# Three expert-weight loads split between SyncE and GpSimd, with short transfers between them

## The chip, the cores and the metric

The kernel runs on one core of one Trainium2 chip. The metric is the device time of one execution in microseconds; the median of three runs of the kernel before is 1204.89 us (1203.92 to 1206.35).

## What is computed

The reference is a trunk of two residual layers on 256 tokens of width 1024, in float32. Layer 0 is a sliding-window attention and a dense SwiGLU. Layer 1 is a stick-breaking attention and a SwiGLU over 8 experts of which each token uses 2. A final RMSNorm follows. The change lies in the experts:

```python
def moe_swiglu(h, router, w_gate, w_up, w_down):
    t = h.reshape(B * S, D)
    top_vals, top_idx = lax.top_k((t @ router), TOP_K)
    gates = jax.nn.softmax(top_vals, axis=-1)
    combine = jnp.sum(jax.nn.one_hot(top_idx, N_EXPERTS) * gates[..., None], axis=1)
    out = jnp.zeros_like(t)
    for e in range(N_EXPERTS):
        out = out + combine[:, e:e + 1] * swiglu(t, w_gate[e], w_up[e], w_down[e])
```

`w_gate` and `w_up` are 8 x 1024 x 3584, `w_down` is 8 x 3584 x 1024: 352 MB of float32 weights, each of which is read once.

## The kernel before, in words

The first part (attention, dense SwiGLU, second attention, router) ends near 390 us. Then come the experts. They are taken one after the other, in an order that the device computes from the router's counts; one turn of this is an *item*, 0 to 7. Items 1, 3, 5 and 7 are light (up to 64 tokens), the others heavy (up to 96).

The weights of an item arrive in `LOADS` = 12 loads, m = 0 to 3 for gate, 4 to 7 for up, 8 to 11 for down. A whole load fills one of six *slots* in SBUF: 128 partitions, a row of 7168 floats (28,672 bytes) in each, 3584 KB together. With 12 loads an item and six slots, load m of item i uses slot m mod 6 and takes over from the load six places ahead of it. SyncE issues all of them, in order, in `expert_loads`: it waits until TensorE has used up the load that the slot held (`load_used`), and issues the transfer, which counts 16 on the slot's semaphore `load_full` when all of it has landed. Loads 6 to 20 of the whole sequence go out in halves (`HALVED`); the three that the change touches, m = 1 of items 2, 3 and 4, do not.

TensorE takes a load in `load`, which waits for `load_full` of the slot, and multiplies out of the slot: gate and up in `gate_or_up`, down in `expert_down`. The last item's down loads come in parts, with a signal for each. GpSimd has no work in the experts; it issues a few small transfers in the first 181 us and casts eight tiles of the second attention.

Two kinds of DMA queue matter below: q1 is the one that SyncE fills, q0 the one that GpSimd fills ("software_dynamic"). The core's 16 DMA engines work for all queues. q8 and q14 bring instructions.

The waits that decide when a slot is free and when it is full:

```python
load_used(sp, *load_before(m, i))
...
sp.dma_start(slot[:, here:SLOT], src[:, here:SLOT]).then_inc(arrived, 16)
```

Of the kernel before, what the change touches and what calls it, by code (L numbers as in the profile page):

```python
# [15 lines left out]
P = 128  # L16
SEQ, D = 256, 1024
TB = SEQ // P
DT = D // P
# [10 lines left out]
E, EDIM = 8, 3584  # L30
# [15 lines left out]
PAIRS = DT // 2  # L46
# [113 lines left out]
def slot_of(m, i):  # L160

    return FILL_ORDER[(min(i, E - 1) * LOADS + m if isinstance(i, int) else (E - 1) * LOADS + m) % SLOTS]
# [6 lines left out]
def parted(i):  # L169

    return not isinstance(i, int) or i >= E - 1
# [5 lines left out]
def halved(m, i):  # L177

    return isinstance(i, int) and i * LOADS + m in HALVED


def refilled_in_halves(m, i):

    return isinstance(i, int) and i * LOADS + m + SLOTS in HALVED


def load_before(m, i):

    if isinstance(i, int):
        i, m = divmod(i * LOADS + m - SLOTS, LOADS)  # L190
        return m, i
    if m >= SLOTS:
        return m - SLOTS, i
    return m + (LOADS - 1 - m) // SLOTS * SLOTS, i - 1


def landed(m, i, k):

    if k is None:
        return 16 * ((i * LOADS + m) // SLOTS + 1)  # L200
    uses = sum(slot_of(n, E - 1) == slot_of(m, E - 1) for n in range(LOADS))
    return k * (16 * uses) + 16 * (((E - 1) * LOADS + m) // SLOTS + 1 - uses)
# [263 lines left out]
def build(nc, a):  # L466

    ctx = ExitStack()
    with ctx:
        def sb(name, shape, dt=F32):  # L470
            return ctx.enter_context(nc.sbuf_tensor(name, shape, dt))

        def sem(name):
            return ctx.enter_context(nc.semaphore(name))
# [17 lines left out]
        slots = [sb(f"slot{n}", [P, SLOT])[:, :] for n in range(SLOTS)]  # L492
# [50 lines left out]
        route = sb("route", [P, 12, TB, E])  # L543
        picks = sb("picks", [P, 12, TB])
        crowd = sb("crowd", [P, 8])
        by_item = sb("by_item", [P, 2 * TB + 2, E])
        order_key = sb("order_key", [P, E])
        order_rank = sb("order_rank", [P, E])
        item_expert = sb("item_expert", [P, E], I32)
# [104 lines left out]
        loads_used = sem("loads_used")  # L654
        half_full = [sem(f"half_full{n}") for n in range(SLOTS)]
        halves_used = sem("halves_used")
        scattered = sem("scattered")
        hidden_ready = sem("hidden_ready")
        x_in_banks = sem("x_in_banks")
# [58 lines left out]
        order_ready = sem("order_ready")  # L718
# [45 lines left out]
        def load_used(eng, m, i):  # L764
            if m in LOAD_ENDS:
                full(eng, load_end(m, i), i)
            else:
                eng.wait_ge(loads_used, i * LOAD_COUNTED[-1] + LOAD_COUNTED[m])
# [91 lines left out]
        def _(sp):  # L860
# [80 lines left out]
            def expert_loads(e, i):  # L941
                for m in range(LOADS):
                    n = slot_of(m, i)
                    here = 0
                    if isinstance(i, int) and i * LOADS + m < SLOTS:
                        slot_clear(n)
                    elif halved(m, i):
                        sp.wait_ge(halves_used, i * LOADS + m - SLOTS + 1)
                        here = TILE
                    else:  # L950
                        load_used(sp, *load_before(m, i))
                    slot, arrived = slots[n], load_full[n]
                    if m < 2 * PAIRS:
                        kind, u = ("gate", "up")[m // PAIRS], m % PAIRS
                        src = a["moe_w_" + kind][0][bass.ds(e, 1), u * 2 * P:(u + 1) * 2 * P, :].rearrange(
                            "o (p r) f -> (o p) (r f)", r=2)
                        if here:
                            sp.dma_start(slot[:, 0:here], src[:, 0:here]).then_inc(half_full[n], 16)
                            load_used(sp, *load_before(m, i))
                        sp.dma_start(slot[:, here:SLOT], src[:, here:SLOT]).then_inc(arrived, 16)  # L960
                        continue
                    w = a["moe_w_down"][0][bass.ds(e, 1), :, :].rearrange("o (p r) d -> (o p) (r d)", p=P)
                    c0 = (m - 2 * PAIRS) * SLOT
                    if parted(i):
                        j = m - 2 * PAIRS
                        signals = [arrived] + [part_full[r] for r, (group, part) in LAST_PARTS.items() if group == j]
                        for first, last, signal in zip(LAST_CUTS[j], LAST_CUTS[j][1:], signals):
                            sp.dma_start(slot[:, first:last], w[:, c0 + first:c0 + last]).then_inc(signal, 16)
                        continue
                    if here:  # L970
                        sp.dma_start(slot[:, 0:here], w[:, c0:c0 + here]).then_inc(half_full[n], 16)
                        load_used(sp, *load_before(m, i))
                    sp.dma_start(slot[:, here:SLOT], w[:, c0 + here:c0 + SLOT]).then_inc(arrived, 16)
# [31 lines left out]
        @block.gpsimd  # L1005
        def _(pool):
            nc.gpsimd.memset(eps[:, :], EPS).then_inc(eps_set, 1)
            nc.gpsimd.memset(ones[:, :], 1.0).then_inc(ones_set, 1)
            pool.wait_ge(ones_set, 1)
            nc.gpsimd.affine_select(out=ident, in_=ones[:, :], compare_op=ALU.is_equal, fill=0.0, base=0, pattern=[[-1, P]],  # L1010
                                    channel_multiplier=1).then_inc(ident_set, 1)
            nc.gpsimd.memset(minus_ones, -1.0).then_inc(ones_set, 1)
            taken(pool, "bias rows")
            pool.dma_start(bias_dram.ap(), bias_rows).then_inc(rows_stored, 16)
            pool.wait_ge(raw_full[AT["q0"]], 16)
            pool.dma_start(other_rows[0:QKV_TILES, :], a["swa_b_qkv"][0].rearrange("(t p) -> t p", p=P)).then_inc(other_rows_loaded, 16)
            pool.dma_start(other_rows[QKV_TILES:OTHERS, :],
                           a["ffn_norm"].rearrange("l (t p) -> (l t) p", p=P)).then_inc(other_rows_loaded, 16)
            pool.dma_start(kv_bias[:, :], a["swa_b_qkv"][0:1, H * HD:].to_broadcast([P, 2 * KV * HD])).then_inc(kv_bias_loaded, 16)
            pool.dma_start(sinks[:, :], a["swa_sinks"].to_broadcast([P, H])).then_inc(sinks_loaded, 16)  # L1020
            pool.wait_ge(hankel_loaded, 16)
            for n in range(2):
                heads = slice(n * H // 2, (n + 1) * H // 2)
                nc.gpsimd.affine_select(out=bias_mask[:, heads, WINDOW:2 * WINDOW], in_=hankel[:, heads, :],
                                        compare_op=ALU.is_ge, fill=MASKED, base=1 - WINDOW,
                                        pattern=[[0, H // 2], [1, WINDOW]], channel_multiplier=1).then_inc(bias_ready, 1)
                nc.gpsimd.affine_select(out=bias_mask[:, heads, 0:WINDOW], in_=hankel[:, heads, :],  # L1027
                                        compare_op=ALU.is_gt, fill=MASKED, base=WINDOW - 1,
                                        pattern=[[0, H // 2], [-1, WINDOW]], channel_multiplier=-1).then_inc(bias_ready, 1)

            taken(pool, "columns")
            pool.wait_ge(masks_ready, 3)
            nc.gpsimd.memset(router, 0.0).then_inc(router_cleared, 1)
            pool.wait_ge(router_cleared, 1)
            pool.dma_start(router[:, :, 0:E], a["moe_router"][0].rearrange("(t p) e -> p t e", p=P)).then_inc(router_loaded, 16)
            pool.wait_ge(router_loaded, 16)
            nc.gpsimd.tensor_tensor(router[:, :, 0:E], router[:, :, 0:E],
                                    gains[3].unsqueeze(2).to_broadcast([P, DT, E]), ALU.mult).then_inc(router_ready, 1)

            for n in range(FT):  # L1040
                pool.wait_ge(fail_ready, n + 1)
                if n >= 2:
                    for half in range(2):
                        full(pool, ("z", n - 2, half))
                nc.gpsimd.tensor_copy(fail_high[n % 2], soft[n % 2]).then_inc(fail_high_ready, 1)  # L1045


        @block.scalar
# [897 lines left out]
        def _(pe):  # L1946
# [162 lines left out]
            for k in range(2):  # L2109
# [6 lines left out]
                n = 2 * KV * HD  # L2116
# [335 lines left out]
            def load(m, i, k):  # L2452

                n = slot_of(m, i)
                if halved(m, i):
                    pe.wait_ge(half_full[n], 16 * ((i * LOADS + m) // SLOTS))
                pe.wait_ge(load_full[n], landed(m, i, k))
                return slots[n]

# [161 lines left out]
```

## Time and profile before

| | us |
|---|---|
| median of three runs | 1204.89 |
| the profiled execution | 1205.94 |
| its span | 1204.1 |
| TensorE busy (share of the span) | 1181.5 (98%) |
| GpSimd busy | 18.2 (2%) |
| TensorE idle for a DMA of expert weights | 9.0 |
| HBM read | 416.86 MB |

The profiled execution is 1.05 us above the median, and 1.84 us lie outside its span. TensorE's busy share is high all along and the DMA engines' share is full from 370 us to near the end, so neither share alone says which of them sets the end. That is read from the few waits of TensorE late in the program, and from what the DMA engines do in the last 20 us.

### The profile page before, as it was taken

What the parts mean: (1) busy time and instruction counts of PE and PEld (TensorE: products, weight loads), DVE (VectorE), ACT (ScalarE), POOL (GpSimd) and SP (SyncE); (2) the same over time, 40 slices, a digit from 0 to 9 for tenths busy, and PEclk for the clock granted to TensorE, in tenths of its full rate; (3) what the DMA queues carried; (4) which work ended last, traced back from release to release, by engine and by line L of the source; (5) the groups of instructions that cost most, each with busy time, mean ns of one, the idle gap of its engine ahead of it and who ended that gap; (6) DMA issues with size and microseconds to landing.
All of it is one profiled execution on the core that took longest, in us unless ns stands there. A gap on an engine that the chain in (4) does not pass through costs nothing.

```text
span 1204.1 us, 20636 instructions
## 1 busy us (share of the span) xinstructions
PE 1181.5 (98%) x9328; PEld 616.9 (51%) x9328; DVE 388.4 (32%) x679; ACT 246.7 (20%) x363; POOL 18.2 (2%) x28
## 2 busy tenths in 40 slices
PE   9999999999999999999999999999999989999996
PEld 7878888889877433343333333433423333333332
DVE  6977666667775402012001201200210200021131
ACT  6675434354554010000010000001001000101101
POOL 3000000000010000000000000000000000000000
PEclk9999999999999999999999999999999999999999
DMA  9445665475548999999999999999999999999995
GB/s 320 154 140 175 194 193 185 130 244 175 178 173 350 424 425 410 403 418 434 427 434 428 428 434 427 430 431 428 430 430 430 429 429 433 427 430 430 429 421 221
DMA packets 64648, 419.27 MB, mean 348 GB/s; under 512 B 3222, under 2 KB 37376, under 8 KB 49840
## 3 DMA queue, kind: packets, MB, share of 16 engines
q1 hardware_dynamic: 64080, 417.17, 85.1%
q8 instruction: 74, 1.21, 0.4%
q10 hardware_dynamic: 272, 0.57, 0.2%
q0 software_dynamic: 208, 0.20, 0.1%
q14 instruction: 14, 0.11, 0.0%
HBM read 416.86 MB, written 1.06 MB: 347 GB/s over the span
## 4 chain that ended last, share of the span: by engine, by line
PE 84%; DMA 8%; DVE 3%; issue 2%; ACT 1%; POOL 1%; SPq 0%; POOLq 0%; DVEq 0%
PE bank L1948 84%; DMA slot<-in_moe_w_gate 4%; DMA slot<-in_moe_w_down 3%; DVE free_later L1533 1%; ACT free_later L1173 1%; DMA free_later<-bias_dram 1%; DMA bias_dram<-free_later 0%; DMA x<-in_x 0%; DVE low_area L804 0%; POOL split_area L1045 0%; PE bank L1991 0%; DVE misc L1543 0%; DVE free_later L835 0%; POOL free_later L1027 0%; PE bank L2187 0%
## 5 line engine op out<-in xcount | busy, mean ns | idle before, releaser
L1948 PE MATMUL bank<-slot,swa_area 128*32 128x448 f32 x5120 | 486.4, 540 | 3.9 <-DMA slot<-in_moe_w_gate 2.5
L1948 PEld LDWEIGHTS bank<-slot,swa_area 128*32 128x32 f32 x5120 | 174.7, 109 | 307.7 <-issue 304.3
L1948 PE MATMUL bank<-split_area 128*128 128x512 f32 (+1 forms) x1104 | 314.7, 360 | 1.1 <-DVE split_area L1432 0.8
L1948 PE MATMUL bank<-slot,misc 128*64 128x512 f32 (+2 forms) x1360 | 258.0, 598 | 6.3 <-DMA slot<-in_moe_w_down 6.3
L1948 PEld LDWEIGHTS bank<-split_area 128*128 128x128 f32 x1104 | 192.8, 189 | 31.9 <-issue 4.1
L1948 PEld LDWEIGHTS bank<-slot,misc 128*64 128x64 f32 (+1 forms) x1360 | 74.1, 128 | 184.2 <-issue 174.2
L1948 PE MATMUL bank<-split_area,low_area 128*128 128x256 f32 x544 | 144.4, 280 | 0.0
L804 DVE TENSOR_TENSOR low_area<-raw_area,split_area 128x2048 fp32r<-128x2048 f32 (+1 forms) x56 | 122.9, 2198 | 47.0 <-ACT split_area L782 47.0
L782 ACT CAST split_area<-raw_area 128x2048 fp32r<-128x2048 f32 (+1 forms) x59 | 107.8, 1835 | 72.5 <-PE bank L1948 69.8
L1948 PEld LDWEIGHTS bank<-split_area,low_area 128*128 128x128 f32 x544 | 103.0, 189 | 4.1
L1832 DVE COPY next_slots<-bank 96x3 f32<-96x3 f32 x8 | 1.2, 156 | 318.9 <-PE bank L1948 318.9
L1842 DVE SCALAR_TENSOR_TENSOR misc<-bank,slot_sum,misc 128x448 f32<-128x448 f32 x40 | 26.7, 667 | 164.2 <-issue 103.8
L1948 PE MATMUL bank<-low_area,split_area 128*128 128x512 f32 (+1 forms) x200 | 76.1, 381 | 0.0
L1313 ACT COPY after_slots<-bank 128x512 f32<-128x512 f32 x8 | 4.7, 586 | 319.8 <-PE bank L1948 319.8
L1307 ACT ACTIVATE misc<-bank 128x448 f32<-128x448 f32 x40 | 21.8, 544 | 224.9 <-PE bank L1948 224.9
L1299 ACT COPY swa_area<-bank 128x256 f32<-128x256 f32 (+1 forms) x14 | 5.9, 418 | 211.4 <-PE bank L1948 211.3
L1818 DVE TENSOR_TENSOR x<-x,bank 128x512 f32<-128x512 f32 x28 | 17.4, 681 | 88.2 <-PE bank L1948 88.2
L1948 PEld LDWEIGHTS bank<-low_area,split_area 128*128 128x128 f32 x200 | 37.6, 188 | 6.5
L1948 PEld LDWEIGHTS bank<-swa_area,qT 128*128 128x128 f32 (+2 forms) x384 | 31.8, 173 | 7.5 <-issue 6.4
L1948 PE MATMUL bank<-swa_area,qT 128*128 128x96 f32 (+5 forms) x384 | 34.1, 273 | 0.1
L1604 DVE TENSOR_REDUCE free_later<-bank 128x256 f32<-128x512 f32 x48 | 31.9, 684 | 1.2
L1805 DVE TENSOR_SCALAR slot_token<-slot_sum 128x4 f32<-128x4 f32 x8 | 1.3, 166 | 88.0 <-PE bank L1948 88.0
(196 smaller groups left out, 483.2 us busy)
## 6 DMA issues: line engine op xcount, KB each, us to landing
slot<-in_moe_w_gate SPq DMA_DIRECT2D x28, 3584.0 KB, 33.0
slot<-in_moe_w_up SPq DMA_DIRECT2D x26, 3584.0 KB, 31.4
slot<-in_moe_w_down SPq DMA_DIRECT2D x23, 3584.0 KB, 36.6
slot<-in_moe_w_down SPq DMA_DIRECT2D x16, 1792.0 KB, 13.3
slot<-in_moe_w_up SPq DMA_DIRECT2D x12, 1792.0 KB, 10.9
slot<-in_moe_w_gate SPq DMA_DIRECT2D x8, 1792.0 KB, 9.9
raw_area<-in_sb_w_qkv SPq DMA_DIRECT2D x12, 1024.0 KB, 5.2
raw_area<-in_ffn_w_down SPq DMA_DIRECT2D x11, 1024.0 KB, 4.8
```

What stands on the lines that cost most here:

```text
L782: nc.scalar.copy(high[n % SPLIT][:, :, 0:c], raw[r][:, :, 0:c]).then_inc(high_done, 1)
L804: nc.vector.tensor_tensor(low[n % RAW][:, :, 0:c], raw[n % RAW][:, :, 0:c], high[n % SPLIT][:, :, 0:c].bitcast(F32), ALU.subtract).then_in ...
L1173: ins = nc.scalar.activation(s[:, n, c0:c1], s[:, n, c0:c1], ACT.Exp, bias=shift[:, m, tb, n:n + 1], accum_out=row_sum[:, m, tb, n:n + 1])
L1299: freed(nc.scalar.copy(gathered[part][:, :, 0:cap], p[:, 0:HALF_T * cap].rearrange("p (t s) -> p t s", t=HALF_T)), ("gather", part))
L1307: freed(nc.scalar.activation(swiglu_part(b), from_bank(p), ACT.Silu), ("g", b))
L1313: freed(nc.scalar.copy(y_joint, p), y_of(i))
L1533: freed(V.tensor_tensor(s[:, 2 * half:2 * half + 2, c0:c1], b[:, 0:2 * n].rearrange("p (j k) -> p j k", j=2), bias_mask[:, first:first + 3 ...
L1604: ins = V.tensor_reduce(out[:, s * SEQ:(s + 1) * SEQ], p.rearrange("p (a s) -> p s a", a=2), axis=AX.X, op=ALU.add)
L1805: link(V.tensor_scalar(slot_token[:, :], slot_sum[:, :, 2], -float(SEQ), float(SEQ), ALU.mult, ALU.add))
L1818: freed(V.tensor_tensor(part, part, p, ALU.add), (back_of(i), tb * DH + dh))
L1842: freed(V.scalar_tensor_tensor(hidden_part, from_bank(p), weight, hidden_part, ALU.mult, ALU.mult), ("u", b))
L1948: return nc.tensor.matmul(out, lhsT, rhs, start=start, stop=stop, **kw)
```

## The change

For m = 1 of items 2, 3 and 4 (`ROWED`) SyncE now transfers partitions 0 to 111 of the slot (`ROWED_AT` = 112). Partitions 112 to 127 are GpSimd's: two transfers of 8 rows each, the even ones and then the odd ones. Ahead of each of them GpSimd issues a transfer of 8 rows of 2 floats into a small new tile, `turns`, that nobody reads, and once, ahead of all, one of 4 such rows. GpSimd waits for the same use of the slot's former load as SyncE does. TensorE waits for a second semaphore, `rows_full`, ahead of these three loads.

```diff
+ROWED = ((1, 2), (1, 3), (1, 4))
+ROWED_AT = P - DT * 2
+ROW_SETS = 2
+def rowed(m, i):
+    return isinstance(i, int) and (m, i) in ROWED
...
+        turns = sb("turns", [P, 2 * (1 + ROW_SETS * len(ROWED))])
...
                         if here:
                             sp.dma_start(slot[:, 0:here], src[:, 0:here]).then_inc(half_full[n], 16)
                             load_used(sp, *load_before(m, i))
+                        if rowed(m, i):
+                            sp.dma_start(slot[0:ROWED_AT, :], src[0:ROWED_AT, :]).then_inc(arrived, 16)
+                            continue
                         sp.dma_start(slot[:, here:SLOT], src[:, here:SLOT]).then_inc(arrived, 16)
...
+            def take_turn(n, k):
+                pool.dma_start(turns[0:n, 2 * k:2 * k + 2], a["moe_router"][0][0:n, 0:2]).then_inc(turn_taken, 16)
+            take_turn(4, 0)
+            pool.wait_ge(order_ready, 1)
+            for m, i in ROWED:
+                e = pool.value_load(item_expert[0:1, i:i + 1], min_val=0, max_val=E - 1)
+                load_used(pool, *load_before(m, i))
+                slot, u = slots[slot_of(m, i)], m % PAIRS
+                src = a["moe_w_" + ("gate", "up")[m // PAIRS]][0][bass.ds(e, 1), u * 2 * P:(u + 1) * 2 * P, :].rearrange(
+                    "o (p r) f -> (o p) (r f)", r=2)
+                for k in range(ROW_SETS):
+                    take_turn(8, 1 + ROW_SETS * ROWED.index((m, i)) + k)
+                    pool.dma_start(slot[ROWED_AT + k::ROW_SETS, :], src[ROWED_AT + k::ROW_SETS, :]).then_inc(rows_full, 16)
+            pool.wait_ge(turn_taken, 16 * (1 + ROW_SETS * len(ROWED)))
...
                 if halved(m, i):
                     pe.wait_ge(half_full[n], 16 * ((i * LOADS + m) // SLOTS))
+                if rowed(m, i):
+                    pe.wait_ge(rows_full, 16 * ROW_SETS * (ROWED.index((m, i)) + 1))
                 pe.wait_ge(load_full[n], landed(m, i, k))
```

On GpSimd, behind the last cast of the second attention, before the change there is only the branch at the program's end; now there follow the transfers, of which these are those for item 2 (the `ISA` rows set addresses from the expert's number):

```order
L1061 CAST split_area<-free_later 128x768 [waits psum_full3,psum_full2,fail_ready]
L1065 DMA turns<-in_moe_router 4x2
L1070 TENSOR_LOAD item_expert [waits order_ready]
L1070 ISA x2
L1065 DMA turns<-in_moe_router 8x2 [waits psum_full3]
L1077 ISA
L1077 DMA slot1<-in_moe_w_gate 8x7168
L1065 DMA turns<-in_moe_router 8x2
L1077 ISA
L1077 DMA slot1<-in_moe_w_gate 8x7168
```

The wait for a psum bank (`psum_full3`) stands ahead of the first short transfer of an item, and nothing but these transfers is behind it on GpSimd.

On SyncE, at the start of item 2's loads, before the change:

```order
L977 TENSOR_LOAD item_expert
L977 ISA x2
L960 ISA [waits loads_used]
L960 DMA slot0<-in_moe_w_gate 128x7168
L960 ISA [waits psum_full3]
L960 DMA slot1<-in_moe_w_gate 128x7168
L960 ISA [waits loads_used]
```

and with it:

```order
L993 TENSOR_LOAD item_expert
L993 ISA x2
L976 ISA [waits loads_used]
L976 DMA slot0<-in_moe_w_gate 128x7168
L974 ISA [waits psum_full3]
L974 DMA slot1<-in_moe_w_gate 112x7168
L976 ISA [waits loads_used]
```

The order stays; the second load has 112 rows in place of 128, behind the same wait as GpSimd's.

## Rows read from the trace of the kernel before

**Rows 1.** The page: busy time, share of the span, instructions; the 40 slices.
```profile
PE 1181.5 (98%) x9328; PEld 616.9 (51%) x9328; DVE 388.4 (32%) x679; ACT 246.7 (20%) x363; POOL 18.2 (2%) x28
DMA  9445665475548999999999999999999999999995
```

**Rows 2.** The chain of waits from 940 us on: start us, us, what.
```profile
939.77 11.32 PE bank L1948 x120
...
951.26 42.55 DMA slot<-in_moe_w_gate
993.81 0.25 issue
994.05 118.15 PE bank L1948 x1040
...
1143.95 40.37 DMA slot<-in_moe_w_down
1184.32 0.04 issue
1184.37 9.75 PE bank L1948 x42
```

**Rows 3.** TensorE's timeline: all its waits for a DMA after 520 us, in brackets.
```profile
951.29 6.22 PE L1948 MATMUL bank<-slot,swa_area 128*32 128x448 f32 x64 [0.25 <-DMA slot<-in_moe_w_up]
959.89 7.90 PE L1948 MATMUL bank<-slot,misc 128*64 128x512 f32 x28 [2.38 <-DMA slot<-in_moe_w_down]
...
985.34 6.23 PE L1948 MATMUL bank<-slot,misc 128*64 128x512 f32 x28 [1.64 <-DMA slot<-in_moe_w_down]
994.05 6.37 PE L1948 MATMUL bank<-slot,swa_area 128*32 128x448 f32 x48 [2.48 <-DMA slot<-in_moe_w_gate]
...
1171.55 3.65 PE L1948 MATMUL bank<-slot,misc 128*64 128x512 f32 x14 [0.33 <-DMA slot<-in_moe_w_down]
1175.80 3.65 PE L1948 MATMUL bank<-slot,misc 128*64 128x512 f32 x14 [0.60 <-DMA slot<-in_moe_w_down]
1180.18 3.62 PE L1948 MATMUL bank<-slot,misc 128*64 128x512 f32 x14 [0.73 <-DMA slot<-in_moe_w_down]
1184.37 9.73 PE L1948 MATMUL bank<-slot,misc 128*64 128x512 f32 x42 [0.57 <-DMA slot<-in_moe_w_down]
```

**Rows 4.** Stretches: PE, PEld, DVE, ACT, POOL busy; clock, DMA share, GB/s.
```profile
520.00:800.00 280.00, 280.00 (x2452) 102.08 (x2445) 36.38 (x108) 12.63 (x24) 0.00 (x0) 1.00 1.01 430
800.00:1140.00 340.00, 332.59 (x2952) 118.25 (x2948) 41.62 (x129) 20.11 (x34) 0.00 (x0) 0.99 1.00 429
...
1176.00:1182.00 6.00, 5.27 (x24) 1.68 (x22) 0.00 (x0) 0.00 (x0) 0.00 (x0) 1.00 0.99 411
1182.00:1184.00 2.00, 1.79 (x8) 0.36 (x4) 0.00 (x0) 0.00 (x0) 0.00 (x0) 1.00 0.70 292
1184.00:1188.00 4.00, 3.63 (x18) 1.47 (x20) 0.00 (x0) 0.00 (x0) 0.00 (x0) 1.00 0.52 216
1188.00:1190.00 2.00, 2.00 (x12) 0.74 (x8) 0.00 (x0) 0.00 (x0) 0.00 (x0) 1.00 0.51 209
1190.00:1192.00 2.00, 2.00 (x12) 1.20 (x10) 0.00 (x0) 0.00 (x0) 0.00 (x0) 1.00 0.39 160
1192.00:1194.00 2.00, 2.00 (x10) 0.36 (x6) 0.00 (x0) 0.00 (x0) 0.00 (x0) 1.00 0.06 23
```

**Rows 5.** DMA queues from 366 to 1190 us: packets, MB, share of 16 engines.
```profile
q1 hardware_dynamic: 16888, 348.82, 99.3%
q8 instruction: 55, 0.90, 0.4%
q14 instruction: 7, 0.06, 0.0%
```

**Rows 6.** The tile slot after 480 us: every transfer's time from issue to landing.
```profile
DMA to landing us min/median/max: 8.0/32.2/46.3
```

**Rows 7.** GpSimd's transfers, by line, busy and mean ns; then its queue on the page.
```profile
L1035 POOL DMA_DIRECT2D misc<-in_moe_router x1 | 0.9, 938 | 0.3 <-POOL misc L1033 0.3
...
L1017 POOL DMA_DIRECT2D misc<-in_ffn_norm x1 | 0.5, 503 | 0.0
...
q0 software_dynamic: 208, 0.20, 0.1%
```

More of the change, by code:

```diff
@@ L656, in build @@
         halves_used = sem("halves_used")
+        rows_full = sem("rows_full")
+        turn_taken = sem("turn_taken")
         scattered = sem("scattered")
```

## The prediction

> **What bounds the kernel now.** The page comes first. TensorE is busy 98% of the span and the DMA engines stand at nine tenths or more from about 370 us to the last slice [rows 1]. Two resources are full at once, so the next view is the chain of waits, read from its end. It goes over a transfer of expert weights twice: one that landed at 993.81 us and one at 1184.32 us, each some 40 us after its issue, and after each TensorE goes on without a break that matters [rows 2]. So the end is set by the landing of weights, with TensorE's last 9.75 us and the final norm behind it.
>
> How hard it is set shows in TensorE's timeline. After 520 us it waits for a DMA eight times: 0.25, 2.38, 1.64 and 2.48 us between 951 and 994 us, then 0.33, 0.60, 0.73 and 0.57 us at the end, 8.98 us in all [rows 3]. Before 951 us TensorE has no idle time on a transfer. If all data came up to 6.7 us earlier, the gain would therefore be passed on whole: 6.75 us of waits lie at or before 994 us and 2.23 us at the end, and they shrink before TensorE itself becomes the bound.
>
> Next I ask why the weights land when they do. From 520 to 1140 us the transfers run at 429 to 430 GB/s with the engines' share at 1.00 [rows 4]; no SyncE wait leaves them dry, since a transfer stays 32.2 us in the queue at the median [rows 6]. 430 GB/s over 16 engines is 26.9 GB/s each, so a row of 28,672 bytes takes an engine 28,672 / 26.9 = **1.07 us**, and a load of 128 rows, 8 to an engine, 8.5 us.
>
> The end of the stage is the row that the change is about. Up to 1182 us all engines work (0.99). From 1184 to 1190 us the share is 0.52 and 0.51, in 1190 to 1192 us 0.39, then 0.06 [rows 4]. Half of the engines are done at about 1182.5 us, and the other half work on for about 9 us (1182.5 to about 1191.5). All 16 got the same number of weight rows, if a transfer is divided evenly, so eight engines were slowed by something else. What else runs is instruction fetch, 55 packets of q8 since 366 us at 0.4% of 16 engines [rows 5]: 0.0035 to 0.0045 of 16 x 824 us is 46 to 59 engine-us. The lag is 8 x 9 = 72 engine-us. So the fetches explain most of it if they use only those eight engines and delay the neighbouring row a little as well. I take it that they do; what matters is only that the lag is there.
>
> **The change part by part.** *SyncE's three transfers shrink from 128 to 112 rows.* 112 / 16 is 7, so every engine has one row less per load: 3 x 1.07 = 3.21 us less work for each of the 16.
>
> *GpSimd's 48 rows.* Six transfers of 8 rows put one row on each of eight engines, if the rows are spread one to an engine. If the six always meet the same eight, those get 6 x 1.07 - 3.21 = +3.21 us, and the others stay at -3.21 us. No row of the trace shows which engines a GpSimd transfer of 8 rows takes. The bounds are: all 48 rows on the engines that finish first (the last landing 3.21 us earlier), and all on those that finish last (3.21 us later). The short transfers tell the mechanism: with 8 short rows between them, the first and the second transfer of 8 rows stand on the same eight engines, if each transfer begins where the one before it ended; without them, they would cover all 16 and nothing would be moved. The Trainium skill says so: "DMA: Bandwidth & Descriptors", section "Why a DMA increments its semaphore by 16 and not by 1", has a GpSimd transfer with fewer than 16 shares take consecutive engines from a cursor that goes round, so 4, 8, 8 rows would come back to one set of eight; by that rule the sum is 3.2 us one way or the other, and no run here shows it yet. I take the early finishers: they have about 9 us to spare, and giving them 3.2 us still leaves them 9 - 2 x 3.2 = 2.6 us ahead of the late ones, so the late ones set the end in either case.
>
> *Seven short transfers*, with 44 rows of 8 bytes. The nearest row is q0 itself: 208 packets at 0.1% of 16 engines [rows 7], 0.0005 to 0.0015 of 16 x 1204 us, 0.05 to 0.14 us a packet. An engine meets 6 or 7 short rows and up to 13 end-of-transfer packets; at the price of q0's packets, most of which are larger, that is at most 20 x 0.14 = 2.8 us, at least nothing. I take 0.2 us, near the low end, since 8 bytes are nothing beside the rows that made up that average.
>
> *GpSimd's issue.* 13 transfers at 0.50 to 0.94 us [rows 7], 7 to 12 us, on an engine with no other work in this stage. Its two rows per engine are asked for when SyncE's load is, and TensorE reaches that load some 30 us later [rows 6], so `rows_full` is satisfied long before `load_full`: nothing. If GpSimd's rows went behind the 32 us queue, they would still land with the load.
>
> *SyncE and TensorE.* SyncE issues as many transfers as before, behind the same waits. TensorE has one more wait ahead of three loads, satisfied each time: below 0.05 us each, nothing.
>
> **Sum.** The late engines: -3.2 + 0.2 = -3.0 us, at each landing from item 4's second load on. At 951.29 and 959.89 us the waits go, at 985.34 and 994.05 us TensorE then goes on 3.0 us earlier, and so at the end [rows 3]. The profiled execution's 1205.94 us becomes 1202.9 us; the median lies 1.05 us lower, at 1204.89 us, so I forecast **1201.9 us**, 0.25% faster. Its own range is 1201.0 to 1203.2 us. A measurement of this kernel can tell about 0.2% (2.4 us) from no change, so this gain lies just beyond the line.
>
> **Rivals.** *The rows go to all engines alike* (the short transfers do not bring the second transfer onto the first's engines, or each transfer is spread over sixteen). Then every engine has 8 rows again and the time is 1204.9 to 1205.1 us. For it: nothing in the trace shows GpSimd's transfers meeting half of the engines. Against it: nothing either. The same time follows from a rule of the Trainium skill, "DMA: Bandwidth & Descriptors", section "Issuing engines are not separate DMA queues": which engine starts a transfer saves only the time of starting it. Chance 0.15.
>
> *The rows meet the late engines* (slower). If the eight engines of the six transfers are those that finish last, or a group that holds the very last of them, the last landing comes 3.2 us later, and with the short rows 3.4 us: 1208.1 to 1208.3 us; if only some of the late ones are met and not the very last, about 1206.5 us. It decides as soon as one of the last engines gets two rows per load. For it: of two halves, the change must hit the right one. Chance 0.15.
>
> *Transfers get in each other's way* (slower). In a full load each engine writes rows of its own; with 7 rows to an engine, and with 16 rows side by side written by eight engines, several engines may write one part of SBUF at once. Where the three writers of one place each run at a third, a GpSimd row takes 3.2 us in place of 1.07: 2 x 2.1 x 3 = 12.8 us more on the early engines, which have 9 - 6.4 = 2.6 us left of their lead, so the end comes 10.2 - 3.2 = 7.0 us later, 1211.9 us. With two writers, 2 x 1.07 x 3 = 6.4 us more, the end comes 6.4 - 2.6 - 3.2 = 0.6 us later, 1205.5 us. Collisions within the 112-row transfers come on top; if each of the three took twice as long, 3 x 7.5 = 22 us. For it: the stage runs at 430 GB/s throughout and has no row that shows more [rows 4]. The Trainium skill, "SBUF — State Buffer", section "Door 1: The DMA port swizzle", puts partitions 112 to 127 on four of sixteen DMA ports of about 27 GB/s; by it the slow case holds whenever eight engines write there at once, and no run here shows it. Against it: the rows are few and the engine can work on its other queue meanwhile. Chance 0.15.
>
> **How the numbers follow.** The forecast has 0.55. Of it I put 0.45 beyond 0.2% and 0.10 within, since 3.0 us is close to 2.4. The first rival's 0.15 is within 0.2%, the second's 0.15 slower but for 0.02, the third's slower but for 0.03: faster 0.45, same 0.30, slower 0.25. The range takes in the forecast's own range, the first two rivals and the third up to 1209.5 us; it leaves out the upper half of the third and a little at the lower end, under 2 in 10.
>
> **What would show it.** In the stretches at the end, the half-rate tail after the loads should shrink from about 9 us to about 2.6 us, as the early engines finish 3.2 us later and the late ones 3.2 us earlier; a tail of 15 us would mean the wrong eight. TensorE's waits at 951 and 960 us should go. GpSimd's queue should hold 48 rows of 28,672 bytes, each near 1.07 us; 2 us or more would speak for collisions, as would a stage rate below 429 GB/s. The prediction is wrong if the last waits of TensorE grow, or if the tail keeps its length.

## The result, and the profile after

The changed kernel takes 1266.37 us (median of six runs, 1262.57 to 1273.44) against 1204.89 us: a ratio of 1.0515, 95% interval 1.0485 to 1.0545. It is 61 us slower. The profiled execution, the slowest of the six, took 1273.44 us, with a span of 1271.8 us, 67.7 us above the span of before; the stretches below add up to that figure and not to 61.

The page of the changed kernel, first its busy line and its slices (the 40 digits are tenths):

```profile
PE 1205.3 (95%) x9328; PEld 627.4 (49%) x9328; DVE 388.2 (31%) x679; ACT 246.7 (19%) x363; POOL 24.8 (2%) x41
...
PEclk9999999999999999999999998878999999999999
DMA  9355665555559999999999999999999999999992
GB/s 312 137 158 175 197 198 163 194 185 188 216 206 428 425 409 407 420 414 247 428 430 346 251 431 422 324 268 422 430 419 392 432 429 432 431 430 429 426 420 116
...
q0 software_dynamic: 624, 1.58, 0.7%
```

The line to read is that of GB/s. Against [rows 1] the DMA engines are as busy as before, 9 in every slice of the experts but the last, but what they move drops three times, to 247, to 251 and to 268 GB/s: once for each of the three loads. The engines are busy and slow. GpSimd's queue went from 0.1% [rows 7] to 0.7%. That is 132 to 153 engine-us (0.0065 to 0.0075 of 16 x 1271.8); less the 10 to 29 of before, the 48 rows took 2.1 to 3.0 us each.

Stretches around the three loads (PE, PEld, DVE, ACT, POOL busy; clock, DMA share, GB/s), changed kernel:

```profile
520.00:568.00 48.00, 48.00 (x478) 17.87 (x471) 9.71 (x25) 2.18 (x4) 2.03 (x4) 1.00 1.01 431
568.00:612.00 44.00, 40.52 (x272) 15.41 (x272) 1.53 (x9) 1.54 (x3) 0.00 (x0) 0.92 1.00 281
612.00:674.00 62.00, 62.00 (x654) 22.66 (x648) 9.65 (x25) 3.27 (x6) 2.02 (x4) 1.00 1.01 430
674.00:738.00 64.00, 55.30 (x380) 18.21 (x376) 4.25 (x15) 1.92 (x4) 0.00 (x0) 0.95 1.00 299
738.00:790.00 52.00, 44.44 (x412) 14.43 (x412) 9.43 (x25) 2.18 (x4) 1.26 (x3) 0.93 1.00 430
790.00:874.00 84.00, 58.08 (x316) 21.20 (x320) 1.82 (x10) 1.54 (x3) 0.77 (x2) 0.78 1.00 323
874.00:1180.00 306.00, 299.67 (x2597) 108.95 (x2589) 37.30 (x103) 14.56 (x26) 0.00 (x0) 0.99 1.00 425
```

Three stretches run at 281, 299 and 323 GB/s with the engines' share at 1.00; all else runs at 425 to 431, as before [rows 4]. Measured in time at 430 GB/s, they lose 149/430 x 44 = 15.2, 131/430 x 64 = 19.5 and 107/430 x 84 = 20.9 us, 55.6 us together, most of the 67.7. Each loss is larger than the one before it.

TensorE's waits in the whole program (total us, times, longest), and two pieces of its timeline with the waits in brackets, changed kernel:

```profile
PE bank L1981 <- DMA slot<-in_moe_w_gate: 30.0, 8, 7.7
PE bank L1981 <- DMA slot<-in_moe_w_down: 19.6, 9, 5.6
PE bank L1981 <- DMA slot<-in_moe_w_up: 3.6, 4, 2.3
```
```profile
729.86 7.88 PE L1981 MATMUL bank<-slot,swa_area 128*32 128x448 f32 x64 [7.57 <-DMA slot<-in_moe_w_gate]
...
847.33 11.88 PE L1981 MATMUL bank<-slot,swa_area 128*32 128x448 f32 x96 [7.69 <-DMA slot<-in_moe_w_gate]
```

53.2 us of waits on expert weights stand where there were 8.98 [rows 3], the first long ones now in items 3 and 4. TensorE's busy time also grew, from 1181.5 to 1205.3 us: in 790 to 874 us the mean granted clock is 0.78, between the two levels of 1.2 and 2.4 GHz, after waits of up to 7.7 us. That does not set the end, because the DMA engines' share stays at 1.00: no transfer lacked a free slot. The chain of waits ends as before [rows 2]:

```profile
1020.91 42.17 DMA slot<-in_moe_w_gate
...
1213.27 38.78 DMA slot<-in_moe_w_down
```

Counted from the trace, the last part of the weights signals that it has landed at 1260.7 us in place of 1193.0, 67.7 us later, exactly what the span grew by.

### The profile page after: what moved, and what is told of

It reads as the page before. It is cut to its first block, busy times and chain, and to the rows that moved or that the text cites. A ratio compares the mean times of both kernels' runs of the same rounds, so it can differ in the third digit from the quotient of the medians.

```text
span 1271.8 us, 20676 instructions
## 1 busy us (share of the span) xinstructions
PE 1205.3 (95%) x9328; PEld 627.4 (49%) x9328; DVE 388.2 (31%) x679; ACT 246.7 (19%) x363; POOL 24.8 (2%) x41
## 3 DMA queue, kind: packets, MB, share of 16 engines
HBM read 416.86 MB, written 1.06 MB: 329 GB/s over the span
## 4 chain that ended last, share of the span: by engine, by line
PE 79%; DMA 13%; another core or an unknown queue 3%; issue 2%; DVE 1%; ACT 1%; POOL 0%; SPq 0%; POOLq 0%; DVEq 0%
PE bank L1981 78%; DMA slot<-in_moe_w_down 7%; DMA slot<-in_moe_w_gate 6%; ACT free_later L1206 1%; PE bank L2024 0%; PE bank L2220 0%; POOL split_area L1061 0%; DVE low_area L817 0%; DVE qT L1962 0%; PE bank L2429 0%; DVE split_area L1465 0%; DVE free_later L1566 0%; ACT free_later L1217 0%; ACT qT L1109 0%
## 5 line engine op out<-in xcount | busy, mean ns | idle before, releaser
L1981 PE MATMUL bank<-slot,swa_area 128*32 128x448 f32 x5120 | 500.7, 551 | 34.7 <-DMA slot<-in_moe_w_gate 30.0
L1981 PEld LDWEIGHTS bank<-slot,swa_area 128*32 128x32 f32 x5120 | 180.7, 111 | 347.1 <-issue 335.7
L1981 PE MATMUL bank<-slot,misc 128*64 128x512 f32 (+2 forms) x1360 | 266.2, 611 | 19.6 <-DMA slot<-in_moe_w_down 19.6
L1981 PEld LDWEIGHTS bank<-slot,misc 128*64 128x64 f32 (+1 forms) x1360 | 77.8, 130 | 202.2 <-issue 184.7
```

The lines of the kernel that those rows point to most:

```text
L1981: return nc.tensor.matmul(out, lhsT, rhs, start=start, stop=stop, **kw)
```

## The experiments

Two theories stood against each other. **Places:** a transfer that does not cover all partitions evenly sends several engines into one part of SBUF, where they share one engine's rate. **Order of engines:** the split itself is free, and GpSimd's rows land on the wrong engines, in the wrong number. Times are medians beside the kernel before on the same chip, ratios with their 95% interval.

### 1. SyncE's 112 rows alone, and the other 16 rows by SyncE

e1 drops all that GpSimd does; e2 has SyncE send the 16 rows as well.

```diff
-pool.dma_start(slot[ROWED_AT + k::ROW_SETS, :], src[ROWED_AT + k::ROW_SETS, :]).then_inc(rows_full, 16)
 # e2 only, on SyncE behind the 112 rows:
+sp.dma_start(slot[ROWED_AT:P, :], src[ROWED_AT:P, :]).then_inc(rows_full, 16)
```

> SyncE sends 112 rows of the three loads and nobody sends the other 16, so rows 112 to 127 of these weights are those of the slot's former load; GpSimd has no transfers at all. Theory A: the loss comes from the 112-row transfers, whose groups of 7 rows no longer coincide with the part of SBUF that one engine writes to in a full load, so engines slow each other. Then most of the 61 us stays: 20 to 60 us over the kernel before. Theory B: the loss comes from GpSimd's 16 rows, eight engines at a time on 16 neighbouring partitions. Then it is gone, and the time is 0 to 4 us below the kernel before, as each engine has a row less three times.

> SyncE sends 112 rows and then the other 16, GpSimd has no transfers. Theory A: 25 to 65 us over the kernel before, about what the change costs. Theory B in its form that GpSimd as the issuer matters: no loss, within 2 us of the kernel before. Theory B in its form that 16 rows on 16 neighbouring partitions are slow whoever sends them: at most four writers to one place for three loads, 3 x 4.3 = 13 us, so 5 to 13 us.

e1: 1238.12 us, ratio 1.0275 (1.0247 to 1.0302), +33.6 us. e2: 1247.57 us, 1.0353 (1.0332 to 1.0374), +43 us. While item 2's 112 rows are under way in e1 (stretches, columns as above):

```profile
578.00:586.00 8.00, 8.00 (x40) 2.73 (x38) 0.00 (x0) 0.00 (x0) 0.00 (x0) 1.00 1.02 239
586.00:594.00 8.00, 8.00 (x48) 2.39 (x48) 0.00 (x0) 0.59 (x1) 0.00 (x0) 1.00 0.98 233
```

Both came out as the first theory had it. More than half of the loss is there without one transfer on GpSimd, and with fewer bytes to move. 239 and 233 GB/s stand where a whole load has 430. The 16 rows cost 9.4 us more even from SyncE; the other 18 us of the change need GpSimd's way of sending them.

### 2. Which partitions a transfer covers

Both kernels let SyncE send 64 rows twice. Only the partitions differ, and with them the rows of the weights that are read. The signals (`then_inc`) are left out below.

```diff
-sp.dma_start(slot[0:ROWED_AT, :], src[0:ROWED_AT, :]).then_inc(arrived, 16)
 # e6: the lower half, then the upper half
+sp.dma_start(slot[0:P // 2, :], src[0:P // 2, :])
+sp.dma_start(slot[P // 2:P, :], src[P // 2:P, :])
 # e10: the even partitions, then the odd ones
+sp.dma_start(slot[0::2, :], src[0::2, :])
+sp.dma_start(slot[1::2, :], src[1::2, :])
```

> SyncE sends the three loads as 64 rows and then the other 64, GpSimd has no transfers, every engine has 8 rows as before. Theory A in its general form (a transfer that does not span 128 partitions makes engines meet at one part of SBUF): each half takes twice its time, 3 x 8.5 = 25 us, 15 to 40 us slower. If only groups of 7 rows, which straddle the borders, are hindered, or under theory B: within 1 us of the kernel before.

> SyncE sends the three loads as the 64 even and the 64 odd partitions, 4 rows to an engine in each, so an engine's rows lie within 8 neighbouring partitions. If a part of SBUF that one engine can fill is 8 neighbouring partitions, nobody meets and the time is that of the kernel before, within 1 us, while the 64 + 64 split cost 44 us. If partitions 32 apart share such a part (the Trainium skill, SBUF — State Buffer, section Door 1: The DMA port swizzle, has it so), engines 4 apart meet, and it costs about as much as 64 + 64: 25 to 45 us.

e6: 1248.24 us, 1.0359 (1.0338 to 1.0379), +43.7 us, a little above the 15 to 40 expected. e10: 1204.65 us, 0.9996 (0.9986 to 1.0006), no difference. The same stretches, e6:

```profile
578.00:586.00 8.00, 8.00 (x40) 2.69 (x38) 0.00 (x0) 0.00 (x0) 0.00 (x0) 1.00 1.02 210
586.00:594.00 8.00, 8.00 (x48) 2.45 (x48) 0.00 (x0) 0.59 (x1) 0.00 (x0) 1.00 1.00 208
```

and e10:

```profile
578.00:586.00 8.00, 8.00 (x40) 2.67 (x38) 0.00 (x0) 0.00 (x0) 0.00 (x0) 1.00 0.97 414
586.00:594.00 8.00, 8.00 (x54) 2.42 (x54) 0.00 (x0) 0.59 (x1) 0.00 (x0) 1.00 1.03 441
```

The same bytes in the same number of transfers by the same queue, at half the rate or at the full one. 64 neighbouring partitions take half of 430 GB/s; every second partition takes all of it. So splitting is free and the choice of partitions is not. The Trainium skill, "SBUF — State Buffer", section "Door 1: The DMA port swizzle", gives the map: partitions p to p+3 and p+32 to p+35 share one of 16 ports, so partitions 0 to 63 have eight ports and the even ones have all 16. The rates of 208 to 210 and of 414 to 441 agree with it, if the engines that work at one time are spread over all the ports that the rows reach. Below, "place" is one such group of eight partitions. e10's expectation had forecast 25 to 45 us from this same map, because it took an engine's four rows to stand in order, so that engines four apart would meet; the time came out as under its other branch, with eight neighbouring partitions as a place. Experiment 6 decides against that branch: e13's rows eight apart would then each have a place to themselves, and they are slow. So it was the order of rows among the engines that e10's expectation had wrong; what the order is was not shown.

That it is the SBUF side which is slow, and not the reading, was not tested for SyncE's transfers. For GpSimd's rows it shows: the same 48 rows of the weights took 2.35 us each at the median into partitions 112 to 127 (the change) and 1.06 us into HBM (e7 below).

### 3. Where GpSimd's rows go, with SBUF left alone

SyncE sends whole loads as before; GpSimd copies as many bytes beside them from HBM to HBM (`aside` is a scratch tensor), so that only its share of the engines counts. In e4 and e5 the 8 rows of a copy are neighbours, in e7, e8 and e11 they are every second row; 4 or 12 short rows go ahead (none at all in e11).

```diff
-pool.dma_start(slot[ROWED_AT + k::ROW_SETS, :], src[ROWED_AT + k::ROW_SETS, :]).then_inc(rows_full, 16)
 # e4, e5: take_turn(4, 0) and take_turn(12, 0)
+pool.dma_start(aside[8 * k:8 * k + 8, :], src[8 * k:8 * k + 8, :])
 # e7, e8: 4 and 12; e11: without every take_turn
+pool.dma_start(aside[k::ROW_SETS, :], src[ROWED_AT + k::ROW_SETS, :])
```

> SyncE sends the three loads whole, as in the kernel before. GpSimd issues the transfers of the change at the same places, with the same short rows between them, but each moves 8 rows of weights from HBM to an unused place in HBM, so nothing more is written to SBUF. It asks which eight engines the cursor of the change meets. If the eight that finish early: within 1 us of the kernel before, as they have some 9 us to spare and get 6.4 us. If eight that finish late, or a group with the last one in it: about 6 x 1.07 = 6.4 us slower, 5 to 10 us. If all sixteen alike: 3.2 us slower.

> The same with 12 short rows ahead of all in place of 4, which would turn a cursor by eight engines more. If the cursor theory holds and the change met the early engines, this one meets the late ones: 5 to 10 us slower; if the change met the late ones, within 1 us of the kernel before. If both kernels take the same time, the number of short rows ahead decides nothing.

> SyncE sends the three loads whole. GpSimd copies the rows of the change from HBM to an unused place in HBM, now every second row on both sides, so that 8 rows stay 8 pieces (the first trial's neighbouring rows had been cut into 16 pieces); short rows as in the change, 4 ahead of all. Nothing more is written to SBUF. If the eight engines of the cursor are early finishers: within 1 us of the kernel before. If they are late ones: 6.4 us slower, 5 to 8 us. If all sixteen share: 3.2 us slower, as measured for the first trial.

> The same with 12 short rows ahead of all, so that a cursor would stand eight engines further on. If the cursor decides, the result is the other one of the two: 5 to 8 us slower if the run with 4 is level, level if that is slower by so much; if the eight are partly early and partly late, 3 to 7 us in both. If all sixteen share: 3.2 us in both.

> The copies from HBM to HBM without any short row. With 4 and with 12 short rows ahead the lags at the end looked alike: six of the early engines and two of the late ones had got 6.4 us of rows. Theory F: a transfer of 8 rows always takes the same eight engines, and the short rows turn nothing. Then this run is like those: 4 to 6 us slower, with the same pattern of lags. Rival: the cursor turns, so without short rows the two transfers meet all sixteen: 3.2 us slower, with all lags as in the kernel before.

```
                                     median    before    ratio (95%)
e4  neighbours, 4 short rows        1207.94   1204.79   1.0027 (1.0017-1.0037)
e5  neighbours, 12                  1208.03   1204.79   1.0031 (1.0021-1.0041)
e7  every second row, 4             1209.77   1205.27   1.0042 (1.0028-1.0056)
e8  every second row, 12            1210.80   1205.27   1.0047 (1.0031-1.0064)
e11 every second row, none          1210.61   1205.93   1.0044 (1.0027-1.0062)
```

e4 and e5 did not do what they were meant to. In the trace neighbouring rows run together and are cut into 96 pieces of 14,336 bytes (535 ns each) over all 16 engines, 3.2 us more for each (48 x 1.07 / 16): the measured +3.2. That confirms the price of a row and says nothing about eight engines. In e7 the rows stay whole (48 pieces, 1062 ns at the median), six of them on each of eight engines. How far behind the first engine each engine ended its last row, in us, sorted, counted from the trace:

```
before  0.0 0.0 0.0 0.2 0.2 0.7 1.4 3.3  7.8 9.0 9.3 9.5 9.7 9.8  9.9 11.5
e7      0.0 0.4 6.2 6.3 6.5 7.2 8.2 8.6  9.2 9.3 9.4 9.6 9.6 11.2 14.7 15.5
```

Six early engines moved up by about 6.4 us and two late ones moved out to 15. The set is six early and two late engines, and the pattern is the same with 4, with 12 and without any short row. The short rows turn nothing here. The trace of e11 has, beside its 48 rows, 144 packets of 4 bytes on GpSimd's queue, 24 to a transfer: as many as one signal from each of 16 engines and one packet more for each of the eight without a row. A short transfer of 4 rows adds 28, one of 12 rows 20. So each of these transfers seems to have a share for all 16 engines, of which eight are all but empty. The price of the wrong set is +4.5 to +5.5 us, so the order of engines cannot explain 61.

### 4. The split by columns

Here every transfer of SyncE covers all 128 partitions, seven eighths of the columns; GpSimd sends the last eighth in 16 transfers of 8 rows (the short transfers write HBM).

```diff
-sp.dma_start(slot[0:ROWED_AT, :], src[0:ROWED_AT, :]).then_inc(arrived, 16)
+sp.dma_start(slot[:, 0:CUT], src[:, 0:CUT]).then_inc(arrived, 16)      # CUT = SLOT * 7 // 8
-pool.dma_start(slot[ROWED_AT + k::ROW_SETS, :], ...)
+rows = slice(k // 4 * QUAD + k % 4, (k // 4 + 1) * QUAD, 4)            # k = 0 to 15
+pool.dma_start(slot[rows, CUT:SLOT], src[rows, CUT:SLOT]).then_inc(rows_full, 16)
```

> SyncE sends seven eighths of the columns of all 128 rows, so each engine keeps its rows; GpSimd sends the last eighth of the columns, 16 transfers of 8 rows that stand 4 partitions apart, each behind 8 short rows. The bytes moved from some engines to others are those of the change. Theory A: the loss is gone, within 3 us of the kernel before to either side; 3 us faster if the transfers of GpSimd do not hinder the others and meet the early engines, 3 us slower if they meet the late ones. Theory B (GpSimd's transfers are what costs): 10 us slower or more.

1258.83 us, 1.0443 (1.0426 to 1.046), +54.3 us. By its expectation this is theory B's answer (GpSimd's transfers are what costs), but it gives no verdict on places, since another cause came in that the change does not have. TensorE's waits and its timeline in e3:

```profile
PE bank L1984 <- DMA slot<-in_moe_w_gate: 62.8, 2, 31.9
```
```profile
632.68 7.86 PE L1984 MATMUL bank<-slot,swa_area 128*32 128x448 f32 x55 [30.93 <-DMA slot<-in_moe_w_gate]
```

GpSimd had issued its last piece for this load at about 582 us, and it landed 50 us later, though a piece of 3584 bytes takes an engine only 140 ns. The packets of the trace show why. Put into one chain for each engine by their starts and ends, from 575 to 628 us, 849 of some 865 packets of GpSimd's queue, its short rows and signals among them, are followed by one of SyncE's: the two queues take turns, one packet each, and a packet of 140 ns waits for a row of about 1 us of the other queue each time.

### 5. One item alone

```diff
-ROWED = ((1, 2), (1, 3), (1, 4))
+ROWED = ((1, 4),)
```

> The change for item 4 alone. In the change the three places cost about 14, 21 and 31 us, read from when the loads landed. Theory: a place costs more the further the engines stand apart when it comes, and the earlier places drive them apart. Then item 4 alone, with the engines 6 to 7 us apart, costs clearly less than 31 us: 14 to 24 us over the kernel before. Rival: the cost belongs to the item. Then 28 to 33 us.

1223.73 us, 1.0153 (1.0132 to 1.0173), +18.5 us. Counted from the trace by the signal of a load's last engine, the three loads landed at 604.8, 729.7 and 864.4 us in the changed kernel and at 589.3, 692.9 and 796.6 us before. They cost 15.5, 21.3 and 31.0 us, together all of the 67.7 at the end. Item 4's load alone costs 18.1 by the same count, so 12.9 of the 31.0 us come from what the two loads ahead of it left behind. What they left is likely the lag between the engines (argued, not shown). The time between a load's first and last engine was 3.7, 5.3 and 6.9 us at items 2 to 4 before and is 7.5, 15.1 and 28.8 us in the changed kernel; in the loads behind it falls back in part, to 4.3, 8.8 and 21.3 us. Three times the cost of item 4 alone would be 55.5 us, the change costs 61.5.

### 6. Rows moved while each place is covered evenly

e13 and e12 leave GpSimd every eighth row; e14 and e15 leave it every fourth (32 rows). e13 and e14 are SyncE's part alone; in e12 and e15 GpSimd sends the rest, in transfers of 8 rows (e15 with no short rows). Without GpSimd's rows the weights are incomplete. The signals are left out again.

```diff
-sp.dma_start(slot[0:ROWED_AT, :], src[0:ROWED_AT, :])
 # e12, e13: 64 + 16 + 16 + 16 rows
+for rows in (slice(0, P, 2), slice(1, P, 8), slice(3, P, 8), slice(5, P, 8)):
+    sp.dma_start(slot[rows, :], src[rows, :])
 # e14, e15: 64 + 32 rows
+sp.dma_start(slot[0::2, :], src[0::2, :])
+sp.dma_start(slot[1::4, :], src[1::4, :])
 # GpSimd, e12:  slot[7 + 8 * k::16, :]
 # GpSimd, e15:  slot[QUAD * k + 3:QUAD * (k + 1):4, :]     QUAD = 32, k = 0 to 3
```

> As the run before, without GpSimd: every eighth row of the three loads is left out and keeps what the slot held. Theory A: nobody meets, every engine has one row less three times, and the gain reaches the end whole: 3.2 us faster, 2.6 to 3.6. If the first term of the prediction's sum was wrong, because fewer rows do not bring the end forward or the three further transfers of SyncE cost something: within 1 us of the kernel before. If a transfer of 16 rows is slow in itself: slower.

> SyncE sends, of each 8 neighbouring partitions, the four even ones in one transfer of 64 and the second, fourth and sixth in three of 16, so that 7 rows of each engine lie where it writes in a full load; GpSimd sends every eighth row, 8 rows in 8 different places at a time, each transfer behind the short rows. Theory A: the 112-row part costs nothing any more, and what is left is GpSimd's rows, each written where another engine writes. If two writers of one place share its rate, a late engine gains a row less and loses it again by sharing, and the two late ones that get rows lose 6 to 13 us: 4 to 12 us slower than the kernel before, far below the change. If writers of one place do not share a rate, the two late engines decide as in the copies: 4 to 6 us slower with rows of 1.07 us. If the loss was GpSimd's rows as such: 25 us slower or more.

> SyncE sends the 64 even partitions and then every fourth one (1, 5, 9 ...) of the three loads, 6 rows to an engine; 32 rows are left out and keep what the slot held; GpSimd has no transfers. Places rule: partitions p to p+3 and p+32 to p+35 are one place with the rate of one engine; both transfers cover the 16 places evenly, unlike the 16 rows 8 partitions apart, which covered eight. Then nobody meets, each engine has 2 rows less three times, and the gain reaches the end whole: 6 x 1.07 = 6.4 us faster, 5.5 to 7. If any transfer of fewer than 64 rows is hindered: slower than the kernel before. If the end does not follow the loads: within 1 us.

> The same, and GpSimd sends the other 32 rows, four transfers of 8 rows 4 partitions apart, each over eight places, without short rows; nothing is left out. By the copies, six early and two late engines get 4 rows three times and all have 2 less: net 2 x 3 x 1.07 = 6.4 us more on those eight, 6.4 us less on the others. If a row written beside the owner of a place costs no more than 1.07 us: the two late ones decide, 5 to 7 us slower. If two writers of one place share its rate: up to twice that for each such row, 8 to 20 us slower. Faster than the kernel before only if the late engines are not among the eight: 3 to 6 us.

```
                            median    before    ratio (95%)
e13 112 rows, every 8th out 1222.70   1206.02   1.0133 (1.0116-1.0150)
e12 with GpSimd's 16        1243.06   1205.93   1.0314 (1.0297-1.0331)
e14 96 rows                 1200.04   1204.45   0.9963 (0.9951-0.9976)
e15 with GpSimd's 32        1220.98   1204.45   1.0139 (1.0122-1.0156)
```

The same two stretches, e13:

```profile
578.00:586.00 8.00, 8.00 (x40) 2.73 (x38) 0.00 (x0) 0.00 (x0) 0.00 (x0) 1.00 1.06 300
586.00:594.00 8.00, 8.00 (x50) 2.44 (x50) 0.00 (x0) 0.58 (x1) 0.00 (x0) 1.00 0.94 265
```

and e14:

```profile
578.00:586.00 8.00, 8.00 (x40) 2.65 (x38) 0.00 (x0) 0.00 (x0) 0.00 (x0) 1.00 1.02 436
586.00:594.00 8.00, 8.00 (x52) 2.43 (x52) 0.00 (x0) 0.58 (x1) 0.00 (x0) 1.00 0.99 427
```

e13 was expected to be even and is not: by the map 16 rows eight partitions apart reach only eight places, and in the trace the slow rows of each load take 2.05 to 2.11 us at the median. e12, built on it, missed its expectation as well: 16.7 of its 37.1 us are e13's, and GpSimd's rows, eight at a time on four places, took 1.55 to 2.95 us. In e14, where 32 rows four apart reach all 16 places, the rate in this stretch is full and the end comes earlier, by 4.4 us (7.0 in the profiled spans of two sessions, 1197.1 against 1204.1), below the 5.5 to 7 expected. The shortfall may come from item 3 (not shown): there, from 701 to 711 us, 12 rows still took about 2.0 us, and the rate from 700 to 705 us was 333 GB/s.

e15 then puts GpSimd's rows on that free ground and loses 16.5 us against the kernel before, 20.9 against e14. Its page:

```profile
q0 software_dynamic: 592, 2.96, 0.8%
```

0.8% of 16 x 1218.8 us, less the queue's 10 to 29 engine-us without the rows, is about 1.4 us for each of 96 rows. The mean hides two kinds: the 48 rows on partitions 0 to 63 took 1.06 to 1.07 us, the 48 on partitions 64 to 127 took 1.55 to 2.09. That is what is seen if GpSimd's eight engines are the ones that fill partitions 0 to 63 in SyncE's loads, so that each row in the other half meets a place whose own engine is also writing.

## Why the prediction was wrong

**The step that failed** is the first term of the sum, "every engine has one row less per load: 3 x 1.07 = 3.21 us less work for each of the 16". It counted engines and not places. The 112 rows alone cost +33.6 us (e1), because neighbouring partitions, cut differently from before, put several engines on one place. By the map cited under experiment 2, no gain was there to be had: the 16 rows taken out lie in four places, the 12 others still take eight rows each, and every row still has to go into its place. Which engine writes which of the 112 rows no view shows, so that the division throws them together is inferred from the rate of 233 to 239 GB/s and from e6 and e10.

**The second step that failed** is the price of GpSimd's rows, 1.07 us each on engines that finish early. They took 1.70 to 3.09 us, 2.35 at the median: partitions 112 to 127 are four places and eight engines write there, while SyncE's transfers go on. They also ran earlier than the prediction had them. Item 2's landed by 585 us, the whole load issued ahead of them by 591 us and their own load's 112 rows by 605 us (counted from the trace), so they met a whole load that the change had not touched. With e1 subtracted this is the remaining 28 us.

**The third rival was the cause, and was sized far too small.** It named the place, the two mechanisms and the rule. Its priced cases ended at 1211.9 us; "on top" it had 22 us for collisions inside the 112-row transfers, as a bound that entered neither the range nor a chance. Measured: 33.6 us for those alone and 61.5 in all. It priced each load by itself. But the three cost 15.5, 21.3 and 31.0 us, where item 4 alone costs 18.1: a load costs more behind another such load. That an engine which was late in one load meets another's place in the next is the likely reason (argued); the lag between the engines falls back only in part.

**What held.** The end is set by the landing of the weights: it moved with the last landing, by 67.7 us, and e14 brought it forward by doing less. The row of 28,672 bytes costs 1.07 us where its place is free (e4, e7). Half of the engines end 8 to 11.5 us late, as the lags of before show. GpSimd's issue and SyncE's order cost nothing that the runs show. **The second rival** was right in part: of GpSimd's eight engines two are late ones, and without any collision the copies cost +4.5 to +5.5 us (e7, e8, e11), so that even with places free the forecast gain would not have come. **The rule of the cursor**, "DMA: Bandwidth & Descriptors" of the Trainium skill, section "Why a DMA increments its semaphore by 16 and not by 1", applied to transfers with eight shares as the prediction did, would have given another set of engines with 12 short rows than with 4, and two sets without any; e7, e8 and e11 took nearly the same time and the lags kept their pattern. So the prediction's use of it failed. The packets of 4 bytes suggest why: the rule is for fewer than 16 shares, and these transfers seem to have 16. **The first rival**, rows alike to all, is what e4 and e5 did, for rows that were neighbours in HBM on both sides; the change's rows were not cut so.

Of the marks that the prediction set, the queue's rows at 2 us or more and the stage rate below 429 GB/s both came in on the side of collisions, and the tail did not shrink: in the changed kernel

```profile
1236.00:1242.00 6.00, 6.00 (x30) 2.01 (x28) 3.37 (x8) 0.00 (x0) 0.00 (x0) 1.00 1.01 415
1242.00:1250.00 8.00, 7.32 (x32) 2.85 (x30) 0.00 (x0) 0.00 (x0) 0.00 (x0) 1.00 0.44 179
1250.00:1254.00 4.00, 3.50 (x16) 1.04 (x14) 0.00 (x0) 0.00 (x0) 0.00 (x0) 1.00 0.10 40
...
1254.00:1262.00 8.00, 7.82 (x36) 3.00 (x32) 0.00 (x0) 0.13 (x1) 0.00 (x0) 1.00 0.06 26
```

the share falls from full to 0.44 for eight microseconds, much as it did before [rows 4], and then, at a share of 0.06, one engine of the 16 works on to near 1262 us.

What stays open is how a transfer of 112 rows is divided among the engines, whether 16 rows spread over all 16 places would run at the full rate, and whether an order of GpSimd's rows exists in which each of its eight engines writes its own place only. e15 suggests one (partitions 0 to 63 only), but it would give work to engines of which two are late, and it was not tried. No version here that moves all the weights beats the kernel before.

## What to carry to other kernels

When large transfers already fill the DMA engines, ask of each one which partitions it covers before asking which engine or queue carries it: all 128, or every second or every fourth, kept 414 to 441 GB/s in the stretches shown here, while 112 or 64 neighbours, or 16 rows eight apart, fell to 208 to 300. Taking rows off a late engine helped only where the places written to had fewer rows as well (e14, not e1). And where a prediction has a rival that names a shared resource, test the part alone first and price it for repeated rounds: the three loads cost 15.5, 21.3 and 31.0 us here, one alone 18.1.

## What the runs showed that was not expected

- GpSimd's transfers of 8 whole rows put all six rows of a run on the same eight engines, whatever short transfers went between (e7, e8, e11: +4.5, +5.5, +4.7 us).
- Rows that are neighbours on both sides in HBM were cut into pieces of 14,336 bytes over all 16 engines (e4, e5); rows two apart were not (e7).
- GpSimd's rows overtook some 20 us of work that waited in SyncE's queue (item 2's landed by 585 us, its 112 rows by 605), while many small pieces on the same queue arrived some 50 us after their issue, though each took an engine 140 ns (e3, a wait of 30.93 us).
- A share of 1.00 of the DMA engines says nothing about their rate: 208 GB/s (e6) and 430 GB/s (738 to 790 us of the changed kernel) both stand beside it.
